# Diagonals for the softmax scale, page loads on three queues, side-by-side column ranges and earlier norm squares in a one-core decoder step

## The chip, the cores and the metric

The kernel runs on one core of a Trainium2 chip. Its engines work side by side, each through its own list of instructions, and meet only at semaphores: TensorE (PE; its weight loads are shown apart as PEld), VectorE (DVE), ScalarE (ACT), GpSimd (POOL) and SyncE (SP), which here only issues DMAs. The metric is the device time of one execution, in microseconds (us).

## The reference

One inference step of a hybrid decoder layer for 512 prompt rows and 64 sample rows (8 sequences of 8), width 1024, all in 32-bit floating point:

```python
# h += W_o [ MLA heads | DSA heads ](RMSNorm(h))
p = softmax(where(causal, s, -inf)); o = einsum('bhts,bsc->bthc', p, ckv)      # MLA, 8 heads
score = einsum('bth,bths->bts', iw, relu(dots)); idx = top_k(score, topk)      # DSA indexer
p = softmax(where(valid, s, -inf)); o = einsum('btgnk,btkgd->btgnd', p, vg)    # DSA, 8 heads
# sample rows: keys and values gathered from 16 pages of 128 rows a sequence (page_table), 2048 rows, and 8 new ones
# h += MemoryCrossAttn(RMSNorm(h), mem)      4 heads, 256 memory rows
# h += PEER(RMSNorm(h)): q = x @ w_pq; two top-16 lists a head; 16 experts a head of 16384
def rms_norm(x, g):
    return x * rsqrt(mean(x * x) + eps) * g
```

Outputs are the two sets of rows after a last norm, and the new cache rows.

## The kernel before

The rows form five blocks t: four of 128 prompt rows and one of the 64 sample rows (`NBLK` = 5, `NS` = 64). The kernel is written engine by engine: each engine's list is the program's own order, with semaphores by hand. Nothing is scheduled by a tool.

`block_a` runs from the start to 746 us. Its parts, in TensorE's order:

- The norm of the input, then `project(t)` (line 1020): a block's rows times W_in in four column ranges c of 442, each to its own PSUM bank (`bank(2 + c)`). ScalarE evacuates ranges 0 and 1 (line 483), VectorE 2 and 3; the RoPE arithmetic and the transposes follow.
- Self attention, `attention(0, 32)`: 32 units of two heads and one block of query rows, 16 of MLA, then 16 of DSA. A unit goes: scores on TensorE (lines 1157 to 1167), row maximum on VectorE (line 783), exp on ScalarE with the sum of each row (line 557), the reciprocal on VectorE (line 796), the weights scaled by it, on ScalarE for units 0 to 23 (`softmax_scale`, line 565) and on VectorE for units 24 to 31 (line 801), then transposes of the scaled weights in blocks of 128 by 128 (line 1180), an evacuation on ScalarE (line 574) and the values (line 1210). VectorE carries the prompt's top-k (lines 772 and 774) between the steps of the first 24 units (`N_TOP`).
- The sample pairs: eight pairs i of two sequences, four of MLA (0 to 3), four of DSA (4 to 7). TensorE issues the scores of pair i + 1 (lines 1298 to 1315) ahead of the turns of pair i (line 1328), its values (line 1346) and groups of W_o (line 1366). ScalarE takes exp of all 2112 columns (line 600), scales them by the reciprocal (line 604) and evacuates the turns (line 613). VectorE does the sample's top-k, the maximum (line 930) and the copy of the values' sum `Oq`.
- The pages of a pair: 32 loads of a page (`load_page`, line 227) into one of three places, `PLACE` = [1, 0, 1, 0, 1, 2, 0, 1] (the place of each pair), each after its page number was read from SBUF into a register (`page_number`, line 224). SyncE loads all pages of pairs 0 to 3 and half of those of pairs 4 to 7; GpSimd loads the other half, after the 128 loads of rotated keys `krT`. `load_kv` reads the numbers of one pair, waits, and issues that pair. Pair 5 has place 2, which waits for W_o (`wo_mm`).
- W_o of the sample rows, the memory norm, `attention(32, 41)` for cross attention (nine units, the last with eight copies in line 815), and W_ox (line 1443) with the additions to h (line 986).

`peer_select` starts with the norm ahead of selection: per block ScalarE squares h with a row sum (line 1724), GpSimd makes the power (line 1706), ScalarE scales (line 1741), TensorE transposes (line 1822), VectorE multiplies by the gain into `xf` (line 1793), ScalarE rounds the high part `xh` (lines 1747 and 1751), VectorE makes the low part `xl` = `xf` − `xh` (line 1783). GpSimd makes the low parts `wl` of the weights W_pq (line 1713). The products of W_pq (line 1846) wait for all of `xl`. `peer_experts` follows to the end.

## Time and profile before

| | us |
|---|---|
| median of three runs | 2265.67 |
| lowest and highest | 2265.02, 2270.05 |
| profiled execution | 2273.11 |
| its span in the trace | 2271.4 |
| `block_a`, to | 746 |
| norm ahead of selection, 746 to 773 | 27 |
| W_pq, 773 to 904 | 131 |
| expert stage, 904 to the end | 1367 |

The profile is one execution, with every instruction's start and length. The stage ends are read from where the lines' groups begin. TensorE is busy 2082.1 us (92% of the span), VectorE 1557.6 (69%), GpSimd 1040.6 (46%) and ScalarE 894.9 (39%). "Granted clock" (PEclk) is the share of TensorE's full speed that the chip let it have; its two levels are 2.4 GHz (1.00) and 1.2 GHz (.50), and its mean over the trace is .946.

### The profile page before, as it was taken

The page shows a single profiled execution, that of the slowest core. Times are in us where ns is not written, and L with a number is a line of the kernel's source. Part 1 is how long each engine was busy: PE and PEld are TensorE (multiplying, and loading weights), DVE is VectorE, ACT ScalarE, POOL GpSimd, SP SyncE. Part 2 cuts the span into 40 slices and gives each one's busy share as a digit, 9 for nine tenths or more (in the row PEclk, how much of TensorE's full clock was granted, in tenths as well). Part 3 has the DMA queues.
Part 4 walks back from the last instruction along what each step waited for, and adds up shares of the span by engine and source line. Part 5 has one row for each costly group of instructions (what it writes and reads, how often), then busy time and mean ns, then how long its engine had stood idle before and what let it go on. Part 6 is the DMA issues. An engine that isn't in the chain of part 4 may idle for free.

```text
span 2271.4 us, 37232 instructions
## 1 busy us (share of the span) xinstructions
PE 2082.1 (92%) x12814; PEld 1716.3 (76%) x12816; DVE 1557.6 (69%) x3185; ACT 894.9 (39%) x1455; POOL 1040.6 (46%) x984
## 2 busy tenths in 40 slices
PE   7978778887788699899999989999999999999997
PEld 4534544454545599899999988888888888888886
DVE  2333783784123388978889835788888888888886
ACT  2115654213322333455555644343443433343333
POOL 1001033443100222187787237778777777763331
PEclk9998779999787799999999999999999999999999
DMA  6000014466710431687898867799999999999983
GB/s 209 13 7 20 1 49 117 123 199 202 276 49 1 179 123 64 187 233 208 228 242 235 261 205 246 269 360 340 354 356 330 336 331 333 335 333 333 332 307 128
DMA packets 242745, 479.96 MB, mean 211 GB/s; under 512 B 49313, under 2 KB 144034, under 8 KB 241314
## 3 DMA queue, kind: packets, MB, share of 16 engines
q1 hardware_dynamic: 168130, 316.70, 41.6%
q0 software_dynamic: 72448, 146.79, 20.3%
q10 hardware_dynamic: 2016, 14.68, 1.8%
q8 instruction: 67, 1.10, 0.2%
q14 instruction: 84, 0.69, 0.1%
HBM read 436.26 MB, written 41.80 MB: 210 GB/s over the span
## 4 chain that ended last, share of the span: by engine, by line
PE 55%; DVE 5%; POOL 4%; issue 1%; DMA 1%; ACT 1%; POOLq 0%; ACTq 0%; DVEq 0%
PE psC L2366 29%; PE psC L2383 19%; PE psB L1846 5%; POOL aS L2063 3%; PE psC L2354 2%; DVE Ul L2192 1%; PE psB L1834 1%; DVE gi L1496 1%; DMA rU<-in_peer_uT 0%; POOL ring L2055 0%; DVE ohC L2208 0%; DMA acts<-stage 0%; ACT Uh L2106 0%; DVE gv L1493 0%; DVE cand L1500 0%
## 5 line engine op out<-in xcount | busy, mean ns | idle before, releaser
L2366 PE MATMUL psC<-xh,Uh 128*128 128x256 f32 (+1 forms) x2048 | 611.5, 299 | 15.6 <-DVE Ul L2192 11.4
L2366 PE MATMUL psC<-xl,Uh 128*128 128x256 f32 (+1 forms) x2048 | 605.4, 296 | 0.0
L2366 PE MATMUL psC<-xh,Ul 128*128 128x256 f32 (+1 forms) x2048 | 605.0, 295 | 0.0
L2366 PEld LDWEIGHTS psC<-xh,Uh 128*128 128x128 f32 x2048 | 387.0, 189 | 29.3 <-DVE Ul L2192 12.5
L2366 PEld LDWEIGHTS psC<-xh,Ul 128*128 128x128 f32 x2048 | 387.4, 189 | 5.5
L2055 POOL DMA_INDIRECT ring<-in_peer_v,idxV x256 | 301.6, 1178 | 186.8 <-DVE h L2249 129.4
L2366 PEld LDWEIGHTS psC<-xl,Uh 128*128 128x128 f32 x2048 | 386.9, 189 | 0.0
L2192 DVE TENSOR_TENSOR Ul<-rU,Uh 128x1024 fp32r<-128x1024 f32 x252 | 307.6, 1221 | 97.1 <-ACT Uh L2106 95.7
L2063 POOL DMA_INDIRECT aS<-acts,idxA x256 | 297.7, 1163 | 138.1 <-issue 77.4
L2249 DVE SCALAR_TENSOR_TENSOR h<-ring,wS,h 128x1024 f32<-128x1024 f32 x256 | 326.3, 1282 | 18.0 <-DMA ring<-in_peer_v,idxV 17.7
L2047 POOL DMA_INDIRECT gates<-gD,idxG x128 | 242.8, 1897 | 144.9 <-DVE idxG L2220 66.9
L2383 PE MATMUL psC<-Vl,Wh 128*128 128x512 f32 (+1 forms) x768 | 303.0, 395 | 0.0
L2383 PE MATMUL psC<-Vh,Wh 128*128 128x512 f32 x768 | 302.7, 394 | 0.0
L2106 ACT ACTIVATE Uh<-rU 128x1024 fp32r<-128x1024 f32 x253 | 266.9, 1055 | 87.2 <-DMA rU<-in_peer_uT 84.5
L2197 DVE TENSOR_TENSOR Vl<-rV,Vh 128x1024 fp32r<-128x1024 f32 x128 | 156.7, 1224 | 107.6 <-ACT Vh L2112 107.5
L2112 ACT ACTIVATE Vh<-rV 128x1024 fp32r<-128x1024 f32 x128 | 135.6, 1059 | 179.0 <-PE psC L2383 178.9
L2383 PE MATMUL psC<-Vh,Wl 128*128 128x512 f32 x512 | 199.8, 390 | 0.0
L2383 PEld LDWEIGHTS psC<-Vh,Wh 128*128 128x128 f32 x768 | 144.1, 188 | 33.5
L2383 PEld LDWEIGHTS psC<-Vl,Wh 128*128 128x128 f32 (+1 forms) x768 | 130.3, 170 | 35.4
L1020 PE MATMUL psA<-arena,xT 128*128 128x442 f32 (+1 forms) x320 | 122.6, 545 | 6.5 <-DMA arena<-in_w_in 4.2
L2139 ACT ACTIVATE stage<-psC 128x256 f32<-128x256 f32 x128 | 49.5, 386 | 162.8 <-PE psC L2366 162.3
L1020 PEld LDWEIGHTS psA<-arena,xT 128*128 128x128 f32 (+1 forms) x320 | 58.2, 183 | 68.4 <-issue 68.3
(314 smaller groups left out, 3031.3 us busy)
## 6 DMA issues: line engine op xcount, KB each, us to landing
rU<-in_peer_uT SPq DMA_DIRECT2D x256, 512.0 KB
rV<-in_peer_v SPq DMA_DIRECT2D x128, 512.0 KB, 4.6
gr<-gates SPq DMA_DIRECT2D x32, 640.0 KB, 6.8
arena<-in_poolM SPq DMA_DIRECT2D x128, 128.0 KB, 2.5
acts<-stage SPq DMA_DIRECT2D x32, 512.0 KB
gates<-gst ACTq DMA_DIRECT2D x6, 2048.0 KB, 8.5
arena<-in_poolD POOLq DMA_DIRECT2D x64, 128.0 KB, 4.1
arena<-in_poolD SPq DMA_DIRECT2D x64, 128.0 KB, 4.1
```

The lines of the kernel that those rows point to most:

```text
L1020: last = M(bank(2 + c, PC, p1=R), xT[:, k, toks(t)], win[:, k, c * PC:(c + 1) * PC], start=(k == 0), stop=(k == KD - 1))
L1846: last = M(bank(2 + 2 * (u % 2) + half, HT), w[:, u % 2, c], x[:, k, half * HT:(half + 1) * HT], start=(k == 0 and w is wh and x is xh), s ...
L2047: pool.indirect_dma_start(places, bass.IndirectOffsetOnAxis(ap=idxG[:, n, s:s + 1], axis=0), gD[:, n, s:s + 1], None, compute_op=ALU.add). ...
L2055: pool.indirect_dma_start(ring(r % RING), None, rows_of_v, bass.IndirectOffsetOnAxis(ap=idxV[:, b, s:s + 1], axis=0)).then_inc(ring_in[r % ...
L2063: pool.indirect_dma_start(aS[:, b, s:s + 1], None, acts, bass.IndirectOffsetOnAxis(ap=idxA[:, b, s:s + 1], axis=0)).then_inc(el_in[q % 2], 16)
L2106: A(Uh[:, b, :], rU[:, b, :], ACT.Copy).then_inc(S["hU"], 1)
L2112: A(Vh[:, s % 2, :], rV[:, s % 2, :], ACT.Copy).then_inc(S["hV"], 1)
L2192: V.tensor_tensor(Ul[:, b, :], rU[:, b, :], Uh[:, b, :].bitcast(F32), ALU.subtract)\
L2197: V.tensor_tensor(Vl[:, s % 2, :], rV[:, s % 2, :], Vh[:, s % 2, :].bitcast(F32), ALU.subtract)\
L2249: V.scalar_tensor_tensor(out=h[:, SPARSE[b], :], in0=ring(r % RING), scalar=wS[:, b, s:s + 1], in1=h[:, SPARSE[b], :], op0=ALU.mult, op1=A ...
L2366: last = M(bank(b + k, hi - lo), a[:, at, c], x[:, d, lo:hi], start=(d == 0 and a is Uh and x is xh), stop=(d == KD - 1 and x is xl))
L2383: last = M(bank(2 * b + n, p1=m), w[:, k, b * P:b * P + m], v[:, k % 2, c], start=(first and a == 0), stop=(final and a == len(parts) - 1) ...
```

## The change

Five edits.

1. `project` of the sample block sends the column ranges in pairs: range c to partitions 64·(c mod 2) and up, two ranges interleaved pass by pass.
2. Attention no longer scales the weights. ScalarE (units 0 to 23) or VectorE (from unit 24) makes a diagonal with the reciprocals on it (`recips_of`), and the transpose becomes a product of the weights with that diagonal. In the sample pairs the transposes stay, the scaling goes, and `Oq` is multiplied by the reciprocal as it is copied.
3. Pages: pairs 1 to 3 have 24 pages on SyncE and 8 on ScalarE, two behind each of four evacuations. Pairs 4 to 7 have 16 on SyncE and 16 on GpSimd as before. On both queues the numbers of pairs 5, 6 and 7 are read in one go behind the loads of pair 4, and pair 5's first half is issued ahead of its wait for W_o.
4. W_ox starts block by block as `at_oe` allows, and the last block's halves lie in two partition ranges.
5. The squares of blocks 0 to 3 and their powers move to the end of `block_a`, behind the additions of W_ox. In `peer_select` `xf` has four halves, and GpSimd makes the second half of `xl` for blocks 0 to 3 ahead of its first `wl`.

```diff
+        SP_SHARE = [PAGES] + 3 * [[x for n, x in enumerate(PAGES) if n % 4 < 3]] + 4 * [PAGES[0::2]]
+        POOL_SHARE = 4 * [[]] + 4 * [PAGES[1::2]]
+        ACT_SHARE = [[]] + 3 * [PAGES[3::4]] + 4 * [[]]
...
-            elif PLACE[i] == 2:
+            if PLACE[i] == 2:
                 eng.wait_ge(S["ss_S"], NB // 2)
+                for page, number in zip(share[i], numbers):
+                    if page[0] == 0:
+                        start_page(eng, i, page, number, done)
                 eng.wait_ge(S["mbs_done"], 1)
                 eng.wait_ge(S["wo_mm"], len(WO))
+                for page, number in zip(share[i], numbers):
+                    if page[0] == 1:
+                        start_page(eng, i, page, number, done)
+                return
...
-            for i in range(NB // 2, NB):
-                load_kv(pool, i, POOL_PAGES, kv_pool)
+            load_kv(pool, NB // 2, POOL_SHARE, kv_pool, page_numbers(pool, NB // 2, POOL_SHARE))
+            late = [page_numbers(pool, i, POOL_SHARE) for i in range(NB // 2 + 1, NB)]
+            for i in range(NB // 2 + 1, NB):
+                load_kv(pool, i, POOL_SHARE, kv_pool, late[i - NB // 2 - 1])
...
+                if i >= 2:
+                    act.wait_ge(S["at_T"], 2 * (i - 1))
                 for j in range(2):
-                    p = probs_of(i, u)[:, j]
-                    nc.scalar.activation(p, p, ACT.Copy, scale=sm[:, 300 + 2 * i + j:301 + 2 * i + j])\
-                        .then_inc(S["at_Pa"], 1)
+                    nc.scalar.activation(recips_of(i, u)[:, j], ident, ACT.Copy,
+                                         scale=sm[:, 300 + 2 * i + j:301 + 2 * i + j]).then_inc(S["at_Pa"], 1)
...
-                act.wait_ge(S["ss_P"], 2 * i + 2)
-                nc.scalar.activation(Ps[:, i % 2, :], Ps[:, i % 2, :], ACT.Copy, scale=ssm[:, 3, i:i + 1])\
-                    .then_inc(S["ss_N"], 1)
...
+                    if c >= 1 and i + 1 < NB and ACT_SHARE[i + 1]:
+                        if i == 0:
+                            act.wait_ge(S["xi_mm"], 20)
+                        else:
+                            act.wait_ge(S["ss_c"], 5 * (i - 1) + c)
+                        for b2, j in ACT_SHARE[i + 1]:
+                            if j // 4 == c - 1:
+                                start_page(act, i + 1, (b2, j), page_number(act, 2 * (p + 1) + b2, j), kv_act)
...
+            for t in range(NBLK - 1):
+                act.wait_ge(S["hx_done"], 2 * t + 2)
+                nc.scalar.activation(squares[:, t, :], h[:, t, :], ACT.Square, accum_out=fst[:, t:t + 1])\
+                    .then_inc(S["fsq_done"], 1)
...
-                    for j in range(2):
-                        p = probs_of(i, u)[:, j]
-                        V.tensor_scalar(p, p, sm[:, 300 + 2 * i + j:301 + 2 * i + j], None, ALU.mult)\
-                            .then_inc(S["at_P"], 1)
+                    dve.wait_ge(S["at_T"], 2 * (i - 1))
+                    V.tensor_tensor(recips_of(i, u), ident.unsqueeze(1).broadcast_to([P, 2, P]),
+                                    sm[:, 300 + 2 * i:302 + 2 * i].unsqueeze(2).broadcast_to([P, 2, P]), ALU.mult)\
+                        .then_inc(S["at_P"], 1)
...
-                V.tensor_copy(Oq, bank(7, P)).then_inc(S["ss_oq"], 1)
+                dve.wait_ge(S["ss_P"], 2 * i + 2)
+                V.tensor_scalar(Oq, bank(7, P), ssm[:, 3, i:i + 1], None, ALU.mult).then_inc(S["ss_oq"], 1)
...
+                if t == NBLK - 1:
+                    for c in (0, 2):
+                        pe.wait_ge(S["pj_act"] if c < 2 else S["pj_dve"], 2 * t)
+                        for k in range(KD):
+                            for side in range(2):
+                                last = M(proj_bank(t, c + side), xT[:, k, toks(t)],
+                                         win[:, k, (c + side) * PC:(c + side + 1) * PC],
+                                         start=(k == 0), stop=(k == KD - 1), skip_group_check=True)
...
-                        last = TR(bank(4 + j, P, a * P), probs_of(i, u)[:, j, a * P:(a + 1) * P], ident)
+                        last = M(bank(4 + j, P, a * P), probs_of(i, u)[:, j, a * P:(a + 1) * P],
+                                 recips_of(i, u)[:, j], start=True, stop=True)
...
-                pe.wait_ge(S["ss_N"], i + 1)
+                pe.wait_ge(S["ss_exp"], i + 1)
...
-            pe.wait_ge(S["at_oe"], n_self + n_cross)
...
+            for t in range(NBLK):
+                pe.wait_ge(S["at_oe"], n_self + min(2 * t + 2, n_cross))
...
+            for t in range(NBLK - 1):
+                pool.wait_ge(S["xh_done"], 2 * t + 2)
+                pool.tensor_tensor(xl[:, 4:8, toks(t)], xf[:, 2 * (t % 2) + 1, :, 0:P], xh[:, 4:8, toks(t)].bitcast(F32),
+                                   ALU.subtract).then_inc(S["xl_pool"], 1)
...
-            pe.wait_ge(S["xl_done"], 2 * NBLK)
+            pe.wait_ge(S["xl_done"], NBLK + 1)
+            pe.wait_ge(S["xl_pool"], NBLK - 1)
```

Two places in the order of instructions. The first is ScalarE at the seam between `block_a` and `peer_select`. In the kernel before its list reads (line 574 is the last evacuation of cross attention, 1724 a square, 1741 the scaling of a block, 1747 and 1751 high parts, 1731 a high part of W_pq):

```order
L574 ACTIVATE arena<-psA 128x256 x6
L72 UNCONDITIONAL_BRANCH
L1716 UNCONDITIONAL_BRANCH
L1724 ACTIVATE xsB,stB<-h 128x1024 x2
L1741 ACTIVATE xsB<-h,stB 128x1024
L1724 ACTIVATE xsB,stB<-h 128x1024
L1741 ACTIVATE xsB<-h,stB 128x1024
L1747 ACTIVATE xh<-xfB 128x4x128 x2
L1724 ACTIVATE xsB,stB<-h 128x1024
```

In the changed kernel the same place reads (line 683 is the square in `block_a`, 1810 the square of the sample block, 1818 the scaling, 1824 the high parts):

```order
L621 ACTIVATE arena<-psA 128x256 x6
L683 ACTIVATE arena,fst<-h 128x1024 x4
L72 UNCONDITIONAL_BRANCH
L1797 UNCONDITIONAL_BRANCH
L1818 ACTIVATE xsB<-h,fst 128x1024
L1810 ACTIVATE qT,fst<-h 64x1024
L1818 ACTIVATE xsB<-h,fst 128x1024
L1824 ACTIVATE xh<-xfB 128x4x128 x2
L1818 ACTIVATE xsB<-h,fst 128x1024
```

Four squares now stand ahead of the seam, and one, of 64 rows, behind the first scaling.

The second place is GpSimd at the same seam. Before, the powers of the five blocks, in pairs of a TENSOR_SCALAR and a TENSOR_TENSOR of one column, are followed by the low parts of W_pq; these are the last rows ahead of them:

```order
L1699 MEMSET zeros 128x512
L1703 TENSOR_SCALAR stB<-stB 128x1
L1706 TENSOR_TENSOR stB<-stB 128x1
...
L1703 TENSOR_SCALAR stB<-stB 64x1
L1706 TENSOR_TENSOR stB<-stB 64x1
L1713 TENSOR_TENSOR wl<-wraw,wh 128x1024 x16
```

In the changed kernel:

```order
L1779 TENSOR_SCALAR fst<-fst 64x1
L1782 TENSOR_TENSOR fst<-fst 64x1
L1784 MEMSET zeros 128x512
L1787 TENSOR_TENSOR xl<-xfB,xh 128x4x128 x4
L1794 TENSOR_TENSOR wl<-wraw,wh 128x1024 x16
```

One power is left there, and four low parts of the activations now stand ahead of GpSimd's 16 products for W_pq. On the queues of SyncE and GpSimd the loads themselves keep their order, except as edit 3 says.

## Rows read from the trace of the kernel before

**Rows 1.** Stretches: us; PE, PEld, DVE, ACT, POOL busy (count); PEclk, DMA, GB/s.
```profile
433.00:617.00 184.00, 147.02 (x1237) 101.38 (x1239) 89.98 (x132) 48.31 (x59) 61.35 (x119) 0.88 0.61 201
...
746.00:773.00 27.00, 9.22 (x40) 7.28 (x40) 14.98 (x22) 17.94 (x27) 8.95 (x14) 0.53 0.46 163
...
904.00:2271.40 1367.40, 1337.82 (x8564) 1230.51 (x8562) 1103.23 (x1801) 603.75 (x844) 849.62 (x650) 0.99 0.86 283
```

**Rows 2.** PE in order of time, projection: start, us, operation, idle before.
```profile
129.92 23.92 PE L1020 MATMUL psA<-arena,xT 128*64 128x442 f32 x64 [0.77 <-ACT arena L483]
...
164.91 0.66 PE L1033 MATMUL psA<-cst,arena 64*128 64x64 f32 x4 [8.70 <-POOL arena L430]
```

**Rows 3.** PEld in order of time, line 1403 (two column ranges side by side).
```profile
625.28 0.14 PEld L1403 LDWEIGHTS psA<-arena,xT 128*64 128x64 f32 x2 [0.29 <-issue]
```

**Rows 4.** Groups of self attention by shape: busy us, mean ns, idle before.
```profile
L565 ACT ACTIVATE arena<-arena,sm 128x128 f32<-128x128 f32 x16 | 5.5, 394 | 0.0
L565 ACT ACTIVATE arena<-arena,sm 128x512 f32<-128x512 f32 x8 | 5.3, 721 | 0.0
...
L801 DVE TENSOR_SCALAR arena<-arena,sm 128x512 f32<-128x512 f32 x8 | 3.5, 485 | 0.1
```

**Rows 5.** Line 1180 alone: durations in ns (min/median/max), first and last start.
```profile
L1180 PE MATMUL psA<-cst,arena x196: 272/273/478, 240.2 to 708.9; 128*128 128x128 f32 x196
```

**Rows 6.** Stretches of self attention, columns as in Rows 1.
```profile
228.00:300.00 72.00, 56.45 (x311) 36.32 (x309) 57.55 (x170) 43.57 (x131) 0.00 (x0) 0.76 0.00 1
300.00:333.00 33.00, 24.86 (x145) 13.60 (x143) 31.30 (x82) 16.73 (x62) 20.03 (x39) 0.68 0.27 73
333.00:358.00 25.00, 20.70 (x162) 11.62 (x162) 16.62 (x43) 16.24 (x49) 1.66 (x4) 1.00 0.12 33
```

**Rows 7.** GpSimd in order of time, last rotated keys, then pages.
```profile
493.98 0.50 POOL L227 DMA_DIRECT2D arena<-in_krT  x1 [0.63 <-issue]
504.14 1.74 POOL L227 DMA_DIRECT2D arena<-in_poolD  x3 [9.66 <-issue]
506.22 7.57 POOL L227 DMA_DIRECT2D arena<-in_poolD  x13 [0.34 <-issue]
...
535.02 7.55 POOL L227 DMA_DIRECT2D arena<-in_poolD  x13 [21.23 <-PE psA L1366]
```

**Rows 8.** The page's DMA issues: KB each, median us to landing.
```profile
arena<-in_poolD POOLq DMA_DIRECT2D x64, 128.0 KB, 4.1
```

**Rows 9.** PE in order of time, sample pairs: scores, turns, W_uv.
```profile
550.37 5.22 PE L1298 MATMUL psA<-arena,bdq 128*64 128x128 f32 x68 [10.36 <-DMA arena<-in_poolD]
...
568.91 6.17 PE L1298 MATMUL psA<-arena,bdq 128*64 128x128 f32 x68 [5.43 <-DMA arena<-in_poolD]
...
588.15 6.77 PE L1298 MATMUL psA<-arena,bdq 128*64 128x128 f32 x68 [5.18 <-DMA arena<-in_poolD]
...
606.06 1.97 PE L1328 MATMUL psA<-cst,arena 128*128 128x128 f32 x8 [1.55 <-ACT arena L604]
...
616.80 0.69 PE L1395 MATMUL psA<-olT,arena 128*64 128x64 f32 x16 [0.69 <-DVE xT L870]
```

**Rows 10.** ACT in order of time, last pair's scaling of the weights.
```profile
603.95 2.06 ACT L604 ACTIVATE arena<-arena,ssm 128x2112 f32<-128x2112 f32 x1 [0.23 <-DVE ssm L938]
```

**Rows 11.** PE in order of time, start of W_ox.
```profile
725.48 20.16 PE L1443 MATMUL psA<-arena 128*128 128x512 f32 x40 [1.79 <-DVE arena L815]
```

**Rows 12.** Line 1783 alone, then the end of the norm ahead of selection.
```profile
L1783 DVE TENSOR_TENSOR xl<-xfB,xh x10: 415/682/2378, 755.4 to 772.6; 128x512 fp32r<-128x512 f32 x8, 128x256 fp32r<-128x256 f32 x2
...
754.89 1.97 PE L1822 MATMUL psB<-cstP,xsB 128*128 128x128 f32 x8 [2.28 <-ACT xsB L1741]
...
766.34 2.35 POOL L1713 TENSOR_TENSOR wl<-wraw,wh 128x1024 fp32r<-128x1024 f32 x1 [0.67 <-ACT wh L1731]
766.86 2.38 DVE L1783 TENSOR_TENSOR xl<-xfB,xh 128x512 fp32r<-128x512 f32 x1
...
773.05 0.61 PE L1846 MATMUL psB<-xh,wh 128*128 128x288 f32 x1 [2.34 <-DVE xl L1783]
```

165 lines of the change are left out of this document (101 added, 64 removed).

## The prediction

> **What bounds the kernel now.** I read the stretches of the trace first, because the shares of the page mix stages with different limits. From 904 us to the end TensorE is busy 1337.8 of 1367.4 us [rows 1]; this is the expert stage, which no edit touches, so whatever the change does is a shift of the time at which that stage begins. Ahead of it the limits change from place to place. In the projection and W_ox TensorE works without a pause. In self attention VectorE is the busiest engine, 57.6 of 72 us and then 31.3 of 33, until the last top-k round; behind it TensorE leads with 20.7 of 25 [rows 6]. In the sample pairs TensorE is busy 147 of 184 us and idles for pages [rows 1, 9]. Between 746 and 773 us it is busy 9.2 of 27, a chain of ScalarE, TensorE and VectorE [rows 1]. So I went edit by edit and looked at what ends last in its stretch.
>
> **Projection of the sample rows.** The 64-row block takes 64 passes in 23.92 us, .37 each, with half of the array's columns in use [rows 2]. Line 1403 is already written in two column ranges side by side, and there two passes of 512 columns, one in each range, come every .14 + .29 = .43 us [rows 3]; two of 442 columns side by side then cost what one costs, .37. That removes 32 × .374 = 11.96 us. In return the two evacuations of an engine start together at the end instead of the first early: one more, between the .39 and .72 of ScalarE's copies of 128 and 512 columns [rows 4], lies ahead of the chain over which TensorE sits idle 8.70 us before 164.91 [rows 2]. Nothing else is late there, so it is **−11.5**, and I keep −9 to −12 for it.
>
> **Diagonals in self and cross attention.** The scaled weights were copied by ScalarE or VectorE and turned by a transpose, one record each, 196 in all [rows 5]. Now a 128-wide diagonal of the reciprocals is built, and each turn is an fp32 product, with two records as every other fp32 product here has. ScalarE's piece falls from up to 721 ns to the 394 ns of the narrow form; VectorE's two pieces of 485 ns become one of 256 columns, which I take at .42 [rows 4]. TensorE pays one more pass a turn. At full clock a pass of 512 columns takes .43 [rows 3], so one of 128 columns is .107, an estimate; at half clock, where the longest record of line 1180 is 478 ns against 273 [rows 5], I take .215. In units 16 to 23 VectorE is busy 31.3 of 33 us [rows 6], so ScalarE's gain and TensorE's loss are both covered: 0. In units 24 to 31 TensorE leads [rows 6]; four of them have six turns (.64 us more) and four have eight (.86), 6.0 in sum, of which a little falls into TensorE's 4.3 idle us of 25: +5. The first 16 units have TensorE busy 56.5 of 72 us at a granted clock of .76 [rows 6]: +2, between −4 (ScalarE was the longer leg) and +6. Self attention **+7**, range −1 to +11. Cross attention has four turns a unit, .43 more at full clock, of which idle time takes half: 7 units at .21 and 1.3 for the last two, **+2.8**, range 0 to 5.
>
> At this place the Trainium skill speaks against the change: Perfetto Trace Analysis, section Transposes, says that logical transposes should be transposes and not ordinary matmuls. The rule would keep the scaling copy; what it would make of the time is the first rival below. The trace has no diagonal product to compare.
>
> **Page loads and sample pairs.** Pairs 1 to 3 get pages from three queues instead of one, and 8 of 32 page numbers and issues leave SyncE. The scaling of 2112 columns on ScalarE, 2.06 us [rows 10], leaves each pair's path, and its place is taken by a multiply inside a copy that VectorE made anyway. These gains come early (up to 14 us at pair 2) but meet a later gate. GpSimd issues the rotated keys to 493.98 us, one in 1.13 us, and this queue isn't changed [rows 7]. It then reads 16 page numbers, 9.66 us to 504.14 or .60 each, and issues 16 pages, 9.65 us to 513.79 [rows 7]. Until now it went on with the numbers of pair 5 alone, hidden in a wait of 21.23 us for W_o, and issued at 535.02 [rows 7]. After the change it reads the numbers of pairs 5, 6 and 7 in one go: 48 × .57 to .60 = 27.4 to 28.9 us, to 541.2 to 542.7. Behind them stand pair 5's pages, 16 × .58 = 9.3, to 551.5, and their landing, 4.1 [rows 8] less what the last few share: scores of pair 5 start at about 554.5, where before they started at 550.37 [rows 9]. (These times keep the clock of the trace of before, counted from the end of self attention, at which the queue starts; edits ahead of it shift all of them alike.) SyncE has the same 48 reads, but starts them by some 8 us earlier, and is no later. So the sum of earlier gains waits there: TensorE will stand idle for some 22 us ahead of pair 5, where it stood 10.36 [rows 9]. What comes behind has its pages issued by 560 and 570 us, before their places are asked for, so the waits of 5.43 and 5.18 us for pages of pairs 6 and 7 go [rows 9]. A pair without a wait took 568.91 − 5.43 − 550.37 = 13.1 us [rows 9]; I let the first take 14.5, since exp of pair 5 still follows the copies of pair 4, and have scores of pair 7 at 582. From there to the first turn of pair 7 (pair 6's turns, exp 2.2) 12.9 us, 594.9, against 606.06; to W_uv 8.6 us at full clock against 10.74 at the half clock of the first turns [rows 9]: 603.5 against 616.80, **−13.3**. Range −8 (clock low as before) to −18.
>
> ScalarE, which issues 8 pages of each of the pairs 1 to 3, reads and starts two behind each of four copies: at GpSimd's prices 2 × (.60 + .58) = 2.4 us between two copies. VectorE's own rounds and W_o lie beside it, and what doesn't fit is lost ahead of the same gate, so I cost it at nothing; without that cover it would be 4 × 2.4 a pair.
>
> **W_ox.** It waited for all of the last eight copies, and TensorE sat idle 1.79 us for them [rows 11]. Blocks 0 to 3 no longer need them: −1.8. The last block's two halves run side by side, two adds end together: −0.2. **−2.0**, range −1 to −3. The squares of blocks 0 to 3 and GpSimd's small powers lie under the 20.16 us of W_ox [rows 11]; if they were not hidden, the last square and power (about 1.8 us) would stand behind the last add.
>
> **Norm ahead of selection.** Before, ScalarE had a square, a scaling and two high parts for each block, and TensorE's turns of a block came each 1.97 + 2.28 us, the 2.28 idle for ScalarE [rows 12]. With the squares gone I take half of that idle time away for blocks 1 to 3, 3.4 us, and block 0 begins .8 earlier, once h and the constants are in. VectorE's low part took 682 ns in the median and 2378 at most, and that one ran beside GpSimd's product of 2.35 us, ending .55 after it [rows 12]; this stall of 1.7 goes. Half of the low parts of blocks 0 to 3 move to GpSimd, ahead of its products, about 1.2 us each (half of 2.35); the last of them and the first product of 2.35 follow the last high part of block 3, which I put at 761.8. So W_pq starts between 765.5 and 768 instead of at 773.05 [rows 12]. I take **−6** (3.4 + .8 + 1.7), range −2 (VectorE held up at each of the four) to −7.5.
>
> The sum is −11.5 + 7 + 2.8 − 13.3 − 2.0 − 6.0 = **−23.0**. The profiled execution took 2273.11 us; the same shift from the median of 2265.67 gives **2242.5**.
>
> **Rivals.**
> 1. Slower: the diagonals lie wholly on the path. All 196 extra passes at the low clock, .215 each, are 42 us; the other terms give 32.8. With more than 32.8 us on the path the kernel is slower, at the end by 9, 2275. For it: the clock is .76 and .68 in two of three stretches. Against it: VectorE is busy 31.3 of 33 us in one of them and covers the added passes, and ScalarE gets shorter [rows 4, 6]. Chance .04.
> 2. GpSimd's numbers are cheaper than .57, or hidden: pair 5's second half is then released by W_o near 535 [rows 7], lands by 545, and everything behind it comes 9 us earlier: 2233.5. Against it: the gap with 16 reads lasts 9.66 [rows 7]. Chance .12. Perfetto Trace Analysis of the Trainium skill, section DMA Optimizations, says that where descriptor generation is the bottleneck, balancing over the engines that can issue may help; this rival is that rule in full, while the forecast has GpSimd's queue as what is left unbalanced.
> 3. VectorE and GpSimd hold each other up in the norm: each low part on GpSimd stops a low part on VectorE, as at 766.86, and the stage gains 2 instead of 6: 2246.5. Chance .15. Perfetto Trace Analysis of the Trainium skill, section Optimizing Scalar/DVE Operations, says that the two share a port, and moving work between them might not help; the row with 2.38 against .68 us agrees.
> 4. The clock stays higher where turns are products: the projection's tail, cross attention and W_ox at .76 and below get 6 to 10 us back: 2234.5. No row shows it. Chance .13.
> 5. The change doesn't do what it says: TensorE gets no gain from the ranges side by side at 442 columns, and a page gate that is later by another 8 us takes most of the pairs' gain: −23 + 11.5 + 8 is −3.5, 2262. Against it [rows 3]. Chance .04.
>
> **How the numbers follow.** My forecast, within 5 us of 2242.5, has .52. The rivals on the low side reach 2233; below 2231 and above 2253 I leave .2. Less than 0.2%, 4.5 us, can't be told from no change. Faster .93: forecast, rivals 2, 3, 4 in full. Same .03 and slower .04: rivals 5 and 1.
>
> **What would show it.** Line 1020's successor for 64 rows takes 12 us; TensorE idles 20 us or more ahead of pair 5's scores with GpSimd's pages as releaser, and not at all ahead of those of pairs 6 and 7; the turns of self attention have two records each, and VectorE stays above .9 busy until unit 23; the last block of W_ox is followed within 20 us by W_pq. It would be wrong if pair 5's scores began before 548 us of the shifted time line or if self attention grew by more than 11 us.

## The result, and the profile after

| | before | changed |
|---|---|---|
| median, us | 2265.95 (5 runs) | 2254.82 (5 runs) |
| lowest to highest | 2265.02 to 2270.05 | 2253.96 to 2256.27 |
| span of the profiled execution | 2271.4 | 2254.6 |

The ratio is 0.9954, with a 95% interval from 0.9934 to 0.9973. The kernel became 11 us faster; I had forecast 23, so the measured time lies outside my range. The traces differ by more, 16.8 us, and that difference has to be explained too.

I cut the changed trace at the same places as before. The columns are those of [rows 1].

```profile
421.00:606.00 185.00, 147.75 (x1263) 96.47 (x1265) 100.75 (x149) 36.62 (x55) 65.14 (x127) 0.89 0.66 216
...
733.00:756.00 23.00, 9.27 (x45) 7.76 (x46) 14.58 (x17) 13.56 (x19) 11.50 (x9) 0.57 0.41 134
...
887.00:2254.60 1367.60, 1337.61 (x8548) 1230.24 (x8546) 1101.52 (x1791) 604.40 (x843) 848.42 (x650) 0.99 0.85 283
```

The expert stage again takes 1367 us and TensorE is busy for 1337.6 of them, so all else is a shift, as in [rows 1]. Next, the marks on TensorE's own time line: the projection of the 64 sample rows, the first transposes behind it, W_uv, and the first product of W_pq.

```profile
128.50 12.09 PE L1077 MATMUL psA<-arena,xT 128*64 128x442 f32 x64 [1.20 <-ACT arena L529]
...
151.80 0.66 PE L1102 MATMUL psA<-cst,arena 64*128 64x64 f32 x4 [8.84 <-POOL arena L465]
...
596.92 0.69 PE L1467 MATMUL psA<-olT,arena 128*64 128x64 f32 x16 [0.69 <-DVE xT L928]
...
754.74 0.61 PE L1927 MATMUL psB<-xh,wh 128*128 128x288 f32 x1 [6.77 <-DVE xl L1860]
```

Against [rows 2, 9, 12] these marks moved by −13.1 (151.80 for 164.91), −19.9 (596.92 for 616.80) and −18.3 us (754.74 for 773.05). Between the second and the third 1.6 us were given back, in a stretch for which I had forecast a gain of 5.2 (W_ox and norm −8.0, cross attention +2.8). One set of rows tells why. At the end of a block each engine has a DRAIN at line 72, and the first instructions behind it start only when the last of these is over. This is GpSimd's drain in the kernel before (duration in ns, then its start):

```profile
L72 POOLq DRAIN  x1: 11138/11138/11138, 656.7 to 656.7; - x1
```

and in the changed kernel, with ScalarE's first instruction behind the seam and VectorE's last two ahead of it:

```profile
L72 POOLq DRAIN  x1: 10530/10530/10530, 722.8 to 722.8; - x1
...
722.58 1.41 DVE L1044 TENSOR_TENSOR h<-psA,h 64x512 f32<-64x512 f32 x2 [2.08 <-PE psA L1514]
...
733.59 1.15 ACT L1818 ACTIVATE xsB<-h,fst 128x1024 f32<-128x1024 f32 x1 [11.91 <-PEq L72]
```

It takes about 11 us in both. In the kernel before the same seam reads (VectorE's last addition, ScalarE's first instruction behind it):

```profile
745.68 0.68 DVE L986 TENSOR_TENSOR h<-psA,h 64x512 f32<-64x512 f32 x1 [1.03 <-PE psA L1443]
...
746.90 1.06 ACT L1724 ACTIVATE xsB<-h 128x1024 f32<-128x1024 f32 x1 [37.18 <-PEq L72]
```

Before, the drain began at 656.7 us and was over by 667.8, while TensorE was busy with the memory rows. In the changed kernel it begins at 722.8, because GpSimd's last instructions in `block_a` are now the powers under W_ox, and it ends at 733.3. The last addition was over at 724.0. ScalarE, TensorE and VectorE stood idle for 9.6 us; before, .54 us passed between the last addition (over at 746.36) and ScalarE's first instruction (746.90).

### The profile page after: what moved, and what is told of

Same layout as the page of the kernel before. It is cut to its first block, busy times and chain, and to the rows that moved or that the text cites. A ratio compares the mean times of both kernels' runs of the same rounds, so it can differ in the third digit from the quotient of the medians.

```text
span 2254.6 us, 37652 instructions
## 1 busy us (share of the span) xinstructions
PE 2081.5 (92%) x13012; PEld 1729.5 (77%) x13012; DVE 1553.3 (69%) x3164; ACT 875.1 (39%) x1447; POOL 1044.9 (46%) x988
## 4 chain that ended last, share of the span: by engine, by line
PE 54%; DVE 5%; POOL 4%; DMA 2%; issue 1%; ACT 1%; SPq 0%; POOLq 0%; ACTq 0%; DVEq 0%
PE psC L2447 28%; PE psC L2464 19%; PE psB L1927 5%; POOL aS L2144 3%; DVE Ul L2273 2%; PE psC L2435 2%; DMA rU<-in_peer_uT 1%; PE psB L1915 1%; POOL ring L2136 1%; DVE gi L1576 1%; DVE ohC L2289 0%; ACT Uh L2187 0%; DVE gv L1573 0%; DMA acts<-stage 0%; DMA wraw<-in_w_pq 0%
## 5 line engine op out<-in xcount | busy, mean ns | idle before, releaser
L2447 PEld LDWEIGHTS psC<-xh,Uh 128*128 128x128 f32 x2048 | 387.6, 189 | 29.2 <-DVE Ul L2273 11.2
L2136 POOL DMA_INDIRECT ring<-in_peer_v,idxV x256 | 307.1, 1200 | 186.8 <-DVE h L2330 130.0
L2330 DVE SCALAR_TENSOR_TENSOR h<-ring,wS,h 128x1024 f32<-128x1024 f32 x256 | 326.3, 1283 | 16.8 <-DMA ring<-in_peer_v,idxV 16.4
L229 POOL DMA_DIRECT2D arena<-in_krT x128 | 63.6, 497 | 100.4 <-issue 61.3
L2464 PEld LDWEIGHTS psC<-Vh,Wl 128*128 128x128 f32 x512 | 96.1, 188 | 17.4
```

Of the source, the lines that this page charges most:

```text
L229: eng.dma_start(dst, T[pool][bass.ds(pg, 1), :, :].rearrange("a q c -> (a q) c")).then_inc(done, 16)
L2136: pool.indirect_dma_start(ring(r % RING), None, rows_of_v, bass.IndirectOffsetOnAxis(ap=idxV[:, b, s:s + 1], axis=0)).then_inc(ring_in[r % ...
L2330: V.scalar_tensor_tensor(out=h[:, SPARSE[b], :], in0=ring(r % RING), scalar=wS[:, b, s:s + 1], in1=h[:, SPARSE[b], :], op0=ALU.mult, op1=A ...
L2447: last = M(bank(b + k, hi - lo), a[:, at, c], x[:, d, lo:hi], start=(d == 0 and a is Uh and x is xh), stop=(d == KD - 1 and x is xl))
L2464: last = M(bank(2 * b + n, p1=m), w[:, k, b * P:b * P + m], v[:, k % 2, c], start=(first and a == 0), stop=(final and a == len(parts) - 1) ...
```

## The experiments

All are variants of the changed kernel, except where it is said, and each has its ratio to the kernel before, measured beside it. The changed kernel itself gave 2254.82 us, and 2249.81 when it was measured again (the last section but one of these). A difference of 5 us between a variant and it is therefore not told by the medians, and I read the smaller effects from stretches of single traces.

### The drain: powers behind the seam

```diff
-            pool.memset(fst[:, 15:16], -0.5).then_inc(S["fms_done"], 1)
-            for t in range(NBLK - 1):
-                pool.wait_ge(S["fsq_done"], t + 1)
...
+            pool.memset(st[:, 15:16], -0.5).then_inc(S["ms_done"], 1)
+            for t in range(NBLK):
+                R = rows(t)
+                if t == NBLK - 1:
+                    pool.wait_ge(S["sq_done"], 1)
```

> The changed kernel with one difference: the squares of blocks 0 to 3 stay under W_ox, but GpSimd's powers on them (8 instructions and a constant) move back behind the seam of the two blocks. Theory A (GpSimd's DRAIN at the end of the first block takes 10 to 11 us wherever it starts; before it started at 656.7 us and was over long before, in the changed kernel it starts at 722.8 because the powers are GpSimd's last work): it starts near 638 again, the gap of 9.6 us between the last addition and ScalarE's first scaling shrinks to about .5, and the whole is 8 to 9 us shorter than the changed kernel, about 2246, 0.991 of before. Rival B (the late squares themselves hold the seam, through ScalarE's and TensorE's own drains): the gap stays near 9 us and the time at 2254 to 2256.

Measured: 2243.18 us, ratio 0.9896 (0.9880 to 0.9913). The squares stayed where they are and the gap went: the drain starts at 634.8 us, and the first transposes of the norm follow the last addition by 3.9 us (725.43 after 721.56) where the changed kernel needs 12.1 (736.12 after 723.99). Rival B falls.

```profile
L72 POOLq DRAIN  x1: 11138/11138/11138, 634.8 to 634.8; - x1
...
720.15 1.41 DVE L1035 TENSOR_TENSOR h<-psA,h 64x512 f32<-64x512 f32 x2 [2.08 <-PE psA L1505]
...
725.43 3.97 PE L1895 MATMUL psB<-cstP,xsB 128*128 128x128 f32 x16 [5.29 <-ACT xsB L1811]
```

The time is 3 us below the 2246 that I expected.

### The drain paid early

```diff
+            pool.drain()
             pool.memset(fst[:, 15:16], -0.5).then_inc(S["fms_done"], 1)
```

> The changed kernel with one more instruction: a DRAIN on GpSimd ahead of its wait for the first square, near 638 us, where it has nothing to do. Theory A1 (the long DRAIN waits for something left behind by the page loads and is paid once): the added one takes 10 to 11 us beside the memory norm, the one at the end of the block then well under 1 us, and the time is that of the run with late powers, about 2246. Theory A2 (each DRAIN behind an arithmetic instruction of GpSimd costs 10 us): the last one stays at 10.5 us and the time at 2254 to 2256.

Measured: 2241.98 us, ratio 0.9891 (0.9874 to 0.9907). GpSimd's two drains in this run (line 478 is the added one):

```profile
L478 POOLq DRAIN  x1: 11138/11138/11138, 635.9 to 635.9; - x1
...
L72 POOLq DRAIN  x1: 49/49/49, 721.5 to 721.5; - x1
```

The first costs 11138 ns, the second 49, though arithmetic lies between them, and ScalarE's first scaling follows the last addition by .53 us (9.60 in the changed kernel). So the price is paid once and not at every drain. That it is for something which the page loads leave behind is my reading; I didn't try a kernel without them. The gap that went is 8 to 9 us in the traces of this run and the last; the medians fell by 11.6 and 12.8 us against 2254.82, and by 6.6 and 7.8 against 2249.81.

### A late instruction in the kernel before

```diff
             norm_rstd("xmem")
+            pool.wait_ge(S["hx_done"], 8)
+            pool.memset(st[:, 158:159], 0.0).then_inc(S["ms_done"], 1)
```

> The kernel before with one difference: GpSimd waits for the eighth addition of W_ox and then writes one unused column, so that its part of the first block ends late. Nothing else is moved. Theory A: its DRAIN starts near 743 us and ends near 753.5, the seam opens by 7 us, and the kernel is 7 us slower than before, about 2273, ratio 1.003. Rival B: no change, 1.000.

Measured: 2272.02 us against 2266.54, ratio 1.0026 (1.0009 to 1.0043).

```profile
L72 POOLq DRAIN  x1: 10672/10672/10672, 732.9 to 732.9; - x1
...
735.70 0.68 DVE L988 TENSOR_TENSOR h<-psA,h 64x512 f32<-64x512 f32 x1 [1.03 <-PE psA L1445]
...
747.57 1.94 PE L1824 MATMUL psB<-cstP,xsB 128*128 128x128 f32 x8 [11.91 <-ACT xsB L1743]
```

One memset of a column, which nobody reads, makes the kernel before 5.5 us slower (7 expected): the drain reaches to 743.6, and the transposes start 11.2 us behind the last addition instead of 4.3.

### Attention without diagonals

```diff
-                    nc.scalar.activation(recips_of(i, u)[:, j], ident, ACT.Copy,
-                                         scale=sm[:, 300 + 2 * i + j:301 + 2 * i + j]).then_inc(S["at_Pa"], 1)
+                    p = probs_of(i, u)[:, j]
+                    nc.scalar.activation(p, p, ACT.Copy, scale=sm[:, 300 + 2 * i + j:301 + 2 * i + j])\
+                        .then_inc(S["at_Pa"], 1)
...
-                        last = M(bank(4 + j, P, a * P), probs_of(i, u)[:, j, a * P:(a + 1) * P],
-                                 recips_of(i, u)[:, j], start=True, stop=True)
+                        last = TR(bank(4 + j, P, a * P), probs_of(i, u)[:, j, a * P:(a + 1) * P], ident)
```

> The changed kernel with attention as in the kernel before: the weights are scaled by ScalarE or VectorE and turned by transposes. Self attention and its surroundings (from the first transpose of the sample rows to the first product of the pairs) took 202.1 us before and 210.6 after. My prediction's step says that the diagonals cost 7 us in self attention and 2.8 in cross attention: this kernel then has 202 to 203.5 us there, and is 8 to 11 us shorter than the changed one, 2244 to 2247. Rival: the 8.5 us come from elsewhere (other starts of transfers), the stretch stays near 210 and the time near 2254. A second rival: the 8.5 us are given back at the page gate of pair 5, since GpSimd's queue starts its keys earlier by as much; it isn't, if the queue starts with the end of self attention.

Measured: 2243.41 us, ratio 0.9897 (0.9881 to 0.9914). From the first transposes of the sample rows to the first product behind self attention it takes 202.7 us (150.73 to 353.40); before 202.1, in the changed kernel 210.6.

```profile
150.73 0.66 PE L1101 MATMUL psA<-cst,arena 64*128 64x64 f32 x4 [8.84 <-POOL arena L465]
...
353.40 0.46 PE L1301 MATMUL psA<-cst,arena 64*128 64x64 f32 x4 [0.97 <-DVE arena L894]
...
588.27 0.69 PE L1465 MATMUL psA<-olT,arena 128*64 128x64 f32 x16 [0.69 <-DVE xT L927]
```

The shift was there at W_uv too (588.27 against 596.92), so the page gate, which counts from the end of self attention, doesn't take it back. In the changed trace the turns have two records each, as forecast:

```profile
L1249 PE MATMUL psA<-arena x392: 275/275/583, 227.2 to 691.2; 128*128 128x128 f32 x196
```

### Diagonals in the first 24 units alone

```diff
-                        last = M(bank(4 + j, P, a * P), probs_of(i, u)[:, j, a * P:(a + 1) * P],
-                                 recips_of(i, u)[:, j], start=True, stop=True)
+                        if i < N_TOP:
+                            last = M(bank(4 + j, P, a * P), probs_of(i, u)[:, j, a * P:(a + 1) * P],
+                                     recips_of(i, u)[:, j], start=True, stop=True)
+                        else:
+                            last = TR(bank(4 + j, P, a * P), probs_of(i, u)[:, j, a * P:(a + 1) * P], ident)
```

(and VectorE scales the weights from unit 24 on, as in the kernel before)

> The changed kernel with one difference: the units from 24 on (the last eight of self attention and cross attention) scale their weights on VectorE and turn them by transposes; units 0 to 23 keep the diagonals. My step put 0 us on units 16 to 23, 2 on the first 16, 5 on the last eight and 2.8 on cross attention. In the traces the starts of the row maxima of units 24 to 31 span 23.7 us before and 27.9 in the changed kernel, the tail is 1.8 longer, units 0 to 16 take 63.4 before and 62.7 to 66.3 with diagonals. If that holds the last eight go back to 23.7 with a tail of 12, and the kernel is 6 to 7 us shorter than the changed one of this group; the first 24 keep what they have. Rival: the added passes keep the clock up, and without them the later units lose it: gain under 3 us.

Measured: 2247.59 us, ratio 0.9917 (0.9900 to 0.9933). The starts of the row maxima divide self attention (us):

| | to unit 0 | 0 to 16 | 16 to 24 | 24 to 31 | tail | sum |
|---|---|---|---|---|---|---|
| before | 69.9 | 63.4 | 33.1 | 23.7 | 12.0 | 202.1 |
| changed | 70.0 | 66.3 | 32.6 | 27.9 | 13.8 | 210.6 |
| changed, again | 62.7 | 63.6 | 32.8 | 28.0 | 13.8 | 200.9 |
| no diagonals | 69.9 | 64.0 | 33.1 | 23.7 | 12.0 | 202.7 |
| first 24 alone | 70.0 | 62.7 | 32.6 | 24.0 | 12.0 | 201.3 |

The last eight units and the tail cost 6.0 us with diagonals; units 16 to 23 gain .5, the first 16 lie between −.7 and +2.9. The two executions of the changed kernel differ by 7.3 us ahead of unit 0, where no diagonal is used. The rival isn't borne out in self attention: without the late diagonals its last eight units lose nothing. The kernel is 6.4 us shorter than the two longer executions of the changed kernel measured beside it (2253.77 and 2254.22; its own stretch ahead of unit 0 is the long one, 70.0 us), but only 2.2 us below the median of the four, and there the intervals overlap.

### Page numbers pair by pair

```diff
-            load_kv(pool, NB // 2, POOL_SHARE, kv_pool, page_numbers(pool, NB // 2, POOL_SHARE))
-            late = [page_numbers(pool, i, POOL_SHARE) for i in range(NB // 2 + 1, NB)]
-            for i in range(NB // 2 + 1, NB):
-                load_kv(pool, i, POOL_SHARE, kv_pool, late[i - NB // 2 - 1])
+            for i in range(NB // 2, NB):
+                load_kv(pool, i, POOL_SHARE, kv_pool, page_numbers(pool, i, POOL_SHARE))
```

> The changed kernel with one difference, on GpSimd's queue alone: the page numbers of pairs 5, 6 and 7 are read pair by pair, each ahead of its own loads, as in the kernel before, and not all 48 behind the loads of pair 4. My step on the page gate says that 48 reads of .55 to .60 us hold pair 5's pages: TensorE waits 19.0 us for them in the changed kernel. Here 16 reads end near 518, the first half is issued by 523 and the second as soon as W_o's eighth group is done; the wait ahead of pair 5's scores falls from 19 to 3 to 7 us, and later waits for pages of pairs 6 and 7 come back (2 to 5 us each), so that from the end of self attention to W_uv it takes 225 to 230 us instead of 234.5, and the whole 2245 to 2250. Rival (the wait is for W_o or the landing of SyncE's half, not for the reads): the stretch and the time, 2255, stay.

Measured: 2246.01 us, ratio 0.9918 (0.9892 to 0.9943). In the changed kernel GpSimd issues pair 5 at 535.58, behind an idle time of 26.39 us with 48 reads in it, and TensorE waits for pair 5 alone:

```profile
535.58 9.37 POOL L229 DMA_DIRECT2D arena<-in_poolD  x16 [26.39 <-issue]
...
547.63 5.50 PE L1370 MATMUL psA<-arena,bdq 128*64 128x128 f32 x68 [19.01 <-DMA arena<-in_poolD]
562.08 3.83 PE L1370 MATMUL psA<-arena,bdq 128*64 128x128 f32 x68 [1.06 <-ACT arena L648]
574.86 3.83 PE L1370 MATMUL psA<-arena,bdq 128*64 128x128 f32 x68 [1.06 <-ACT arena L648]
```

With the reads pair by pair the wait is spread:

```profile
525.86 6.27 PE L1368 MATMUL psA<-arena,bdq 128*64 128x128 f32 x68 [7.46 <-DMA arena<-in_poolD]
541.12 3.83 PE L1368 MATMUL psA<-arena,bdq 128*64 128x128 f32 x68 [1.10 <-DMA arena<-in_poolD]
561.74 5.41 PE L1368 MATMUL psA<-arena,bdq 128*64 128x128 f32 x68 [8.89 <-DMA arena<-in_poolD]
585.36 0.69 PE L1465 MATMUL psA<-olT,arena 128*64 128x64 f32 x16 [0.69 <-DVE xT L926]
```

The wait ahead of pair 5 falls from 19.01 to 7.46 us, but pair 7 now waits 8.89. From the end of self attention (352.59) to W_uv it is 232.8 us instead of 234.6, a gain of 1.8 where I expected 5 to 10 (seven other traces with the changed kernel's loads have 234.1 to 237.1). The time lies within the 2245 to 2250 that I expected, but not by this gain. The gate was where I had put it, and behind it stood another one, the 16 reads and 16 issues ahead of pair 7 (GpSimd issues its pages from 546.33 to 555.66). The rest of this kernel's lead over the changed one is not the edit's: its trace has self attention at 200.6 us, the shorter of the two lengths in the table.

### The first low part of W_pq behind VectorE's last

```diff
                 pool.wait_ge(S["wh_done"], u + 1)
+                if u == 0:
+                    pool.wait_ge(S["xl_done"], NBLK + 1)
```

> The changed kernel with one difference: GpSimd's first low part of W_pq waits for VectorE's last low part of the norm. In the changed kernel the last three low parts of VectorE take 6.27 us beside GpSimd's two products (5.27), where alone they took .68, .42 and .42. Theory P (the two engines hold each other up): the three take 1.6 to 2 us, TensorE's first product of W_pq comes 18.62 − 4.4 = 14.2 us after the first turns, but the second one has to wait for the low part of W_pq, 2.4 us more, so that the sum gains 2 to 2.5 us: about 2252.5. Rival (VectorE waits for something else there, the high parts): the three stay above 4 us and the whole gets 2 to 3 us slower.

Measured: 2250.74 us, ratio 0.9922 (0.9894 to 0.9950). VectorE's last three low parts and GpSimd's products beside them, in the changed kernel:

```profile
748.41 6.27 DVE L1860 TENSOR_TENSOR xl<-xfB,xh 128x512 fp32r<-128x512 f32 x3
749.13 5.27 POOL L1794 TENSOR_TENSOR wl<-wraw,wh 128x1024 fp32r<-128x1024 f32 x2
```

and here:

```profile
745.81 1.99 DVE L1862 TENSOR_TENSOR xl<-xfB,xh 128x512 fp32r<-128x512 f32 x3
747.95 4.67 POOL L1796 TENSOR_TENSOR wl<-wraw,wh 128x1024 fp32r<-128x1024 f32 x2 [1.37 <-DVE xl L1862]
```

The same three operations take 1.99 us instead of 6.27 when GpSimd's products are held back, and the norm is shorter by 1.9 us (16.7 instead of 18.6 from the first transposes to W_pq). The first product of W_pq comes later than the 14.2 us that I expected, since it waits for GpSimd's low part itself:

```profile
750.44 0.58 PE L1929 MATMUL psB<-xh,wh 128*128 128x288 f32 x1 [5.07 <-POOL wl L1796]
```

The Trainium skill has a rule for this in SBUF — State Buffer, section SBUF: two separate sides: a VectorE operation with two SBUF inputs and a GpSimd one that reads SBUF take a shared pair of ports as a lock for a whole instruction. The rows agree: one low part took 2556 ns at most in the changed kernel, against 682 in the median here. The median of this run, 2250.74, lies between the two of the changed kernel and can't show a gain of 2 us.

### All low parts on VectorE

```diff
-            for t in range(NBLK - 1):
-                pool.wait_ge(S["xh_done"], 2 * t + 2)
-                pool.tensor_tensor(xl[:, 4:8, toks(t)], xf[:, 2 * (t % 2) + 1, :, 0:P], xh[:, 4:8, toks(t)].bitcast(F32),
-                                   ALU.subtract).then_inc(S["xl_pool"], 1)
...
                 if t >= 1:
                     low(t - 1, 0)
+                    low(t - 1, 1)
```

> The changed kernel with one difference: VectorE makes all low parts of the norm ahead of selection, GpSimd none (edit 5's second half undone, its four halves of xf kept). My step has GpSimd's share inside a gain of 6 us for this stage; my third rival says that GpSimd's share gains nothing. From the first turns to the first product of W_pq it took 22.4 us before and 18.6 in the changed kernel. By my step it takes 20 to 22 here and the whole is 2 to 3 us longer, 2257; by the rival 18 to 19 and 2255.

Measured: 2249.07 us, ratio 0.9929 (0.9903 to 0.9955).

```profile
749.61 0.61 PE L1920 MATMUL psB<-xh,wh 128*128 128x288 f32 x1 [4.01 <-DVE xl L1855]
```

From the first transposes, at 733.67, that is 15.9 us, 2.7 less than with GpSimd's share. Both of my expectations are missed, the step's by more: GpSimd's low parts cost time, since they push its first product of W_pq from 6.5 us behind the first transposes (740.14) to 13.0 (749.13 in the changed kernel), into VectorE's last three. This too is read from one trace each; the medians don't tell this kernel from the changed one.

### The old page loads

```diff
-        SP_SHARE = [PAGES] + 3 * [[x for n, x in enumerate(PAGES) if n % 4 < 3]] + 4 * [PAGES[0::2]]
+        SP_SHARE = 4 * [PAGES] + 4 * [PAGES[0::2]]
...
-        ACT_SHARE = [[]] + 3 * [PAGES[3::4]] + 4 * [[]]
+        ACT_SHARE = 8 * [[]]
```

(and the numbers pair by pair on both queues, pair 5 whole behind W_o)

> The changed kernel with the page loads as in the kernel before: SyncE alone for pairs 0 to 3, both queues for pairs 4 to 7, page numbers pair by pair, pair 5 issued whole behind W_o. The scaling of the pairs' weights stays away. From the end of self attention to W_uv it took 249.8 and 243.3 us in two traces with the old loads and 234.2 to 237.0 with the changed kernel's. If the new loads make that gain, this kernel takes 240 to 245 there and is 6 to 10 us longer than the changed one. If the gain is that of the scaling that went (2.06 us on each pair's path), it stays at 234 to 238, and the kernel within 2 us of the changed one: the split over three queues would then be worth nothing behind the page gate.

Measured: 2256.78 us, ratio 0.9951 (0.9933 to 0.9969).

```profile
362.06 0.46 PE L1291 MATMUL psA<-cst,arena 64*128 64x64 f32 x4 [0.98 <-DVE arena L883]
...
462.42 6.71 PE L1358 MATMUL psA<-arena,qlTs 128*64 128x128 f32 x68 [9.29 <-DMA arena<-in_poolM]
...
600.78 0.69 PE L1455 MATMUL psA<-olT,arena 128*64 128x64 f32 x16 [0.69 <-DVE xT L916]
```

From 362.06 to W_uv it is 238.7 us, between the two bands that I expected; against 234.5 in the changed kernel's first trace the new loads give 4.2 us, less than I expected of them. The row at 462.42 is pair 2's scores, behind a wait of 9.29 us for its pages, where the changed kernel waits 3.66. What is left, 4.6 us against the 243.3 of one trace with the old loads and the scaling, would be the scaling's; with 6.5 us between two traces of the kernel before (below) that isn't shown. By the medians this kernel is 7.0 us longer than the changed one beside it, with intervals that overlap a little.

### The changed kernel again

> The changed kernel itself, unaltered, beside the three others of this group. In the trace of its first execution self attention took 210.6 us from the first transposes of the sample rows to the first product of the sample block, while three other kernels that share this part took 200.6, 205.5 and 205.5. If that part varies from chip to chip, the median here may be 2249 to 2255; the DRAIN of 10.5 us at the seam and the wait of 17 to 21 us for pair 5's pages are there again.

Measured: 2249.81 us (2243.57 to 2254.22), ratio 0.9934 (0.9913 to 0.9954). Two of its four runs are near 2244 and two near 2254. Its profiled execution took 2243.57. The stretch behind the projection, in the first trace and in this one (the columns of [rows 1]):

```profile
173.00:222.00 49.00, 37.92 (x125) 18.89 (x124) 22.92 (x59) 21.61 (x38) 6.23 (x13) 0.77 0.08 21
```

```profile
173.00:215.00 42.00, 31.03 (x128) 15.77 (x127) 22.98 (x59) 22.04 (x38) 6.49 (x13) 1.00 0.09 25
```

The instructions are the same, 125 and 128 records, and the granted clock is .77 in one and 1.00 in the other: 7 us. Some executions keep 2.4 GHz in this stretch and others don't. By its times the kernel before seems to have both kinds too (2254.89 and 2256.72 beside a median of 2266.5), but no trace of a short one was taken. What decides between them no run here shows. The drain of 10530 ns is there again.

### What the runs point to

The first combination has the early drain, attention without diagonals, page numbers pair by pair, and the ordered low part.

> Four edits on the changed kernel at once: the early DRAIN on GpSimd, scaled weights and transposes in attention, page numbers pair by pair on GpSimd, and the first low part of W_pq behind VectorE's last. Each is measured or expected alone: the DRAIN −10 to −13 us, attention −8 to −11, numbers −5 to −10, low part −2. If they add up the kernel takes 2224 to 2232 us. If the gain of the page numbers or of attention is given back at the rotated keys or at a later load, 2233 to 2238.

Measured: 2231.41 us, ratio 0.9855 (0.9829 to 0.9882). The second one makes the low parts of the norm on VectorE.

> Early DRAIN on GpSimd, scaled weights and transposes in attention, page numbers pair by pair on GpSimd, and all low parts of the norm on VectorE. It differs from the run of four edits in the last one. There the norm ahead of selection took 16.7 us from the first turns to the first product of W_pq, with the low parts all on VectorE 15.9: 2229 to 2232. If VectorE's work with GpSimd beside it is slower where nothing waits at the seam, 2233 to 2236.

Measured: 2230.39 us, ratio 0.9834 (0.9816 to 0.9851), 37 us below the kernel before and 19 to 24 below the changed one. The two can't be told apart, their intervals overlap. The edits add up nearly: the stretches of the single runs have 9.1 us (drain), 7.9 (attention), 1.8 (numbers) and 1.9 (low part), 20.7 in sum, and from 2249.8 to 2254.8 that gives 2229 to 2234.

## Why the prediction was wrong, point by point

| step | forecast | traces | |
|---|---|---|---|
| projection | −11.5 | −11.7, and −1.4 from an earlier start | size as forecast |
| self attention | +7 (−1 to +11) | +8.5; −1.2 in the repeat, at a higher clock ahead of unit 0 | diagonals 4.8 to 8.4, within its range |
| sample pairs | −13.3 (−8 to −18) | −15.3; against another trace of before −8.8 | mechanism right, size open |
| cross attention and W_ox | +.8 | −2.5 | missed, cause in part open |
| seam | 0 | +9.1 | **the step that failed** |
| norm ahead of selection | −6 (−2 to −7.5) | −5.0 | size right, reason in part wrong |

No run takes the side-by-side ranges of the projection or the earlier start of W_ox out alone; what they gave is read from the two traces.

**The seam.** I wrote that the squares and "GpSimd's small powers lie under the 20.16 us of W_ox". They do, all four of them. What I left out is what stands behind GpSimd's last instruction: its drain of 10.5 us. I priced what would happen if the powers were not hidden (1.8 us), and never asked when GpSimd had been finished before: at 657 us, 90 us ahead of the seam. The row was in the trace of before, under the line of the block's end, though not among busy times. Three runs show the cause from both sides: without the late powers the gap closes, with a drain paid early it closes too, and one late memset opens it in the kernel before. One of my own signs pointed here: W_pq was to follow the last block of W_ox within 20 us, and it follows the last addition by 30.8 (723.99 to 754.74), with late powers by 22.2 (721.56 to 743.80). Two other signs failed by little: TensorE idles 19.0 us ahead of pair 5 instead of 20 or more, and VectorE is busy 58.3 of 75 us in the first 16 units (215 to 290 us), not above .9; it was at 57.6 of 72 before.

**The pairs, and the profiled execution of before.** I made the sum against one execution of 2273.11 us and applied it to a median of 2265.67. Those 7 us are not spread evenly. The run with the late memset has nothing changed ahead of W_ox, so its trace is a second one of this part of the kernel before; these rows answer to [rows 9]:

```profile
364.16 0.46 PE L1235 MATMUL psA<-cst,arena 64*128 64x64 f32 x4 [0.97 <-DVE arena L840]
...
582.57 3.83 PE L1300 MATMUL psA<-arena,bdq 128*64 128x128 f32 x68 [2.81 <-DMA arena<-in_poolD]
...
607.48 0.69 PE L1397 MATMUL psA<-olT,arena 128*64 128x64 f32 x16 [0.69 <-DVE xT L872]
```

From 364.16 to 607.48 are 243.3 us, against 249.8 in the trace that I read. The wait for pair 7's pages is 2.81 us here and 5.18 there, and the clock of the scores behind it is the full one (3.83 us, not 6.77). So 6.5 of the 15.3 us that the two first traces show belong to one execution of the kernel before. That is enough for the 5.7 us between 16.8 in the traces and 11.1 in the medians, though two traces can't say what is usual. The gate itself came as forecast: 48 reads at .55 us each (26.39 us), scores of pair 5 at 547.63, where my 554.5, moved by the 4.6 us by which self attention ended earlier, says 549.9; no page wait ahead of pairs 6 and 7; W_uv 2.0 us earlier than the 598.9 that follows in the same way. The Trainium skill gives a floor of some 600 ns for a tensor load (DMA: Bandwidth & Descriptors, section Latency and other measured facts). The .55 to .60 us from one page number to the next come near it, but they hold register operations too; the load's own record on GpSimd is 288 ns in the median of the trace of before:

```profile
L224 POOLq TENSOR_LOAD <-pts x248: 282/288/492, 183.8 to 571.5; - x124
```

**The diagonals.** The last eight units with their tail cost 6.0 (forecast 5), units 16 to 23 gave .5 (0), the first 16 took up to 2.9 (2). The rule of the Trainium skill on transposes (Perfetto Trace Analysis, section Transposes) agrees with these runs: without the diagonals self attention is 7.9 us shorter than in the changed kernel's first trace. The first rival, 42 us and a slower kernel, did not come: in the first 24 units, where VectorE was the busiest engine before, the diagonals cost at most 2.4.

**Cross attention and W_ox.** I had +.8 and the traces −2.5 from W_uv to the last addition. In cross attention the products of line 1265 take 11.65 us, where the same 64 took 13.84 in the kernel before; the run without diagonals has 11.57, and the run with diagonals in the first 24 units alone, whose cross attention has none either, 13.84 again (before, changed, without diagonals, first 24 alone):

```profile
709.86 13.84 PE L1195 MATMUL psA<-arena 128*128 128x32 f32 x64 [0.56 <-ACT arena L574]
```

```profile
692.05 11.65 PE L1265 MATMUL psA<-arena 128*128 128x32 f32 x64 [0.56 <-ACT arena L621]
```

```profile
680.53 11.57 PE L1263 MATMUL psA<-arena 128*128 128x32 f32 x64 [0.62 <-ACT arena L620]
```

```profile
682.39 13.84 PE L1268 MATMUL psA<-arena 128*128 128x32 f32 x64 [0.56 <-ACT arena L621]
```

So product turns here, my fourth rival, are not what did this, and what did stays open. Nor does a run bear out the 2.8 us that I gave to diagonals in cross attention: from W_uv to the last addition eight traces with them have 125.5 to 127.1 us, and four without them 124.2 to 127.2. The idle 1.79 us ahead of W_ox went, as forecast.

**The norm.** The stage went from 26.15 us (746.90 to 773.05) to 21.15 (733.59 to 754.74). I had put 1.7 of the gain on a stall of VectorE that would go. It did not go but came back larger, 4.3 us in the last three low parts, and the run with all low parts on VectorE puts it down to GpSimd's share: my third rival, right in kind. With a stall that grew, the rest of the stage must have given more than the 4.2 us that I had counted for it; no run takes the squares apart.

**Sum.** −13.1 + 8.5 − 15.3 − 2.5 + 9.1 − 5.0 = −18.3 at the first product of W_pq; what follows takes 1.5 us longer, which makes the −16.8 of the traces. With −8.8 for the pairs the whole is −10.3, and the medians say −11.1. The two runs in which only the seam is mended have 2243.18 and 2241.98, where I had forecast 2242.5; that agreement is partly luck, since the gain forecast for the pairs is 4.5 us more than the 8.8 against the second trace of before, and cross attention with W_ox came out 3.3 better than forecast.

## What to carry to other kernels

Before you move work to an engine's end of a block, look up when that engine was finished before and what stands behind its last instruction: the drain at a block's end counts as work of that engine, though no busy time shows it. If the engine must work late, let it drain while it has nothing to do. And take two executions of the kernel before when a sum rests on waits for transfers: here one pair's page wait and its clock made 6.5 us between two of them.

## What the runs showed of the hardware

GpSimd's first drain behind its loads took 11137 or 11138 ns in the five traces where it began between 624 and 657 us, and 10530 to 10672 in the nine where it began between 709 and 733; a second drain, 84 to 86 us later and behind eight arithmetic instructions, took 49 ns in three traces. VectorE's low parts of 512 columns took .68 us alone and up to 2.56 beside a product of GpSimd. And a stretch of TensorE work with equal instructions took 42 or 49 us, at a granted clock of 1.00 or .77, in two executions of one kernel.
